# Who issues the loads of an expert's token rows: SyncE between the weights, or GpSimd on its own queue

## The chip, the cores and the metric

One core of one Trainium2 chip runs the whole program. The metric is the device time of one execution in microseconds (us), the median of a few runs.

## The reference

Two layers over 256 latent and 256 context tokens of width 1024: a convolution module in layer 0 and differential attention in layer 1, each followed by a mixture of 16 experts. The change lies in the mixture of experts, whose result is computed by this loop; each token has a non-zero gate for two experts:

```python
def _moe(h, router_w, router_b, w_gate, w_up, w_down):
    ...
    out = jnp.zeros_like(h)
    for e in range(N_EXPERTS):
        a = jax.nn.silu(h @ w_gate[e]) * (h @ w_up[e])
        out = out + gates[:, e:e + 1] * (a @ w_down[e])
    return out
```

`w_gate` and `w_up` are 1024 x 512 and `w_down` is 512 x 1024 for each expert, all in float32. Layer 0 sends 512 tokens through it (1024 pairs of token and expert), layer 1 the 256 latent tokens (512 pairs).

## The kernel before, in words

The kernel is written by hand, one instruction stream for each engine, tied together by semaphores. Each stream runs its instructions in the order in which they are written.

**Routing and scattering.** After the norm of a layer, TensorE turns the activations into rows and ScalarE copies them to `W` (`Wt`). VectorE works out for each token the two places of its row in a list sorted by expert (`slot`), and for each expert the place of its first row (`offI`). GpSimd then writes every token's row twice to the tensor `token_rows` in DRAM (`Hs`) with indirect DMAs (L532): eight of them in layer 0 and four in layer 1. Their landings are counted by the semaphore `scat`.

**The experts.** For expert e a block of up to M rows of the sorted list is loaded from `token_rows` into `hrow` (two buffers, the first part of the tile `UB`): M is 128 in layer 0 (512 KB) and 64 in layer 1 (256 KB). This is `load_rows`, L455 to L462. TensorE turns the rows (`rows`, L702, by the helper `turn`, L601) and VectorE copies the turned rows to `hT` (L1373). `gate_up` (L706, products of L684) multiplies by the gate and up weights, ScalarE and VectorE form the activation (L1042, L1391), `turned` (L723) turns it, and `down` (L728, products of L698) multiplies by the down weights. In layer 0 each of the two halves of 64 rows is computed only where the expert has that many rows. The result goes to `yrow` (in the tile `V`), and GpSimd scatters it to `expert_rows` in DRAM (`write`, L542 to L558). TensorE's order is `gate_up(e)`, `turned(e-1)`, `rows(e+1)`, `down(e-1)`.

**The weights.** An expert has three pieces of 2 MB (2048 KB): gate, up and down; piece n is piece n mod 3 of expert n div 3. There are eight slots for them: six in `ring`, and the tiles `W` and `H`, which hold activations before. SyncE issues all of them with `load_piece` (L448), in order, each after a wait for the last products that read its slot (`free`): for most gate pieces from piece 12 on that is a `down`, for the others a `gate_up`. Pieces 0 to 5 are loaded before the routing, piece 6 goes to `H` once the activations are turned, and piece 7 goes to `W` once the scatter has read it. Piece 8 must wait for `gate_up(0)`.

**Where the row loads stand before.** SyncE issues them too, between the weights, so that they travel on the same DMA queue (q1) in the order of issue: the rows of experts 0 and 1, then piece 7, the rows of expert 2, pieces 8 and 9, the rows of expert 3, and from there three pieces (L477) and one `load_rows(e + 3)` (L481). The last three pieces of that order are 45, 46 and 47, and the rows of expert 15 stand between 45 (its gate) and 46 (its up). A row load e of 2 or more waits until the rows of expert e-2, in the same buffer, are turned (`h_t`). GpSimd's own DMAs, the scatters and the writes of results, travel on q0.

Of the kernel before, what the change touches and what calls it, by code (L numbers as in the profile page):

```python
# [28 lines left out]
NTOK = SEQ + CTX  # L29
# [9 lines left out]
E = 16  # L39
# [42 lines left out]
TM = [P, P // 2]  # L82
# [99 lines left out]
def build(nc, a, out):  # L182
    with ExitStack() as ctx:
# [45 lines left out]
        offI = sb("offI", [P, 24], I32)  # L229
# [16 lines left out]
        hrow = UB[:, 0:2 * D].rearrange("p (b d) -> p b d", b=2)  # L246
# [15 lines left out]
        Hs = nc.dram_tensor("token_rows", (2 * NTOK + P, D), F32, kind="Internal").ap()  # L262
# [30 lines left out]
        hs_pad = sem("hs_pad")  # L293
# [38 lines left out]
        TL = [NT, SEQ // P]  # L332
# [92 lines left out]
        def _(sp):  # L425
# [17 lines left out]

            def experts(l):
                m = moes[l]
                M = TM[l]

                def load_piece(n):  # L448
                    e, k = divmod(n, 3)
                    key = ("moe", l, e, k)  # L450
                    free(key)
                    slot = PLACE[key][0]
                    sp.dma_start(slot_tile(slot), expert_srcs(l, e)[k]).then_inc(w_in[slot], 16)

                def load_rows(e):  # L455
                    r = sp.value_load(offI[0:1, e:e + 1], min_val=0, max_val=2 * NTOK)
                    if e < 2:
                        sp.wait_ge(m.scat, 32 * TL[l])
                        sp.wait_ge(hs_pad, 16)
                    else:  # L460
                        sp.wait_ge(m.h_t, 2 * (e - 1))
                    sp.dma_start(hrow[0:M, e % 2, :], Hs[bass.ds(r, M), :]).then_inc(m.h_in[e % 2], 16)  # L462

                for n in range(6):
                    load_piece(n)
                sp.wait_ge(m.route_p, 1)
                sp.wait_ge(m.rows_t, 2 * TL[l])
                load_piece(6)
                sp.wait_ge(m.slot_r, 1)
                load_rows(0)  # L470
                load_rows(1)
                load_piece(7)
                load_rows(2)
                n = 8
                for e in range(E):
                    for _ in range(2 if e == 0 else 3):
                        if n < 3 * E:  # L477
                            load_piece(n)
                            n += 1
                    if e + 3 < E:  # L480
                        load_rows(e + 3)  # L481
                sp.wait_ge(m.h_in[0], 16 * (E // 2))
                sp.wait_ge(m.h_in[1], 16 * (E // 2))

                sp.wait_ge(m.over_r, 1)
                n_over = sp.value_load(novI[0:1, 0:1], min_val=0, max_val=OVER)
                with sp.If(n_over > 0):
                    with sp.Fori(0, n_over) as j:
                        e = sp.value_load(ovI[0:1, 0, bass.ds(j, 1)], min_val=0, max_val=E - 1)
                        step_done(sp, m, j, "free")  # L490
                        for k, src in enumerate(expert_srcs(l, e)):
                            sp.dma_start(slot_tile(SETS[l][0][k]), src).then_inc(m.o_w, 16)
                    sp.wait_ge(m.end, 1)
                with sp.Else():
                    sp.nop()
# [22 lines left out]
        def _(pool):  # L518
# [6 lines left out]
            def experts(l):  # L525
                m = moes[l]
                T, M, NH = TL[l], TM[l], TM[l] // MH
                pool.wait_ge(m.slot_r, 1)
                for t in range(T):
                    pool.wait_ge(m.rows_c, 2 * (t + 1))  # L530
                    for k in range(2):
                        pool.indirect_dma_start(  # L532
                            Hs[:, :], bass.IndirectOffsetOnAxis(ap=slot[:, k * NT + t:k * NT + t + 1].bitcast(U32), axis=0),
                            Wt[:, t, :], None).then_inc(m.scat, 16)
                if l == 0:
                    pool.wait_ge(hs_pad, 16)
                for b in range(2):
                    pool.nop().then_inc(m.y_free, 1)
                pool.wait_ge(m.over_r, 1)
# [2 lines left out]
                def write(e):  # L542

                    def half(h):
                        pool.indirect_dma_start(Yhalf, bass.IndirectOffsetOnAxis(ap=wrow[:, e, h:h + 1].bitcast(U32), axis=0),  # L545
                                                y_part(e % 2, h), None).then_inc(m.y_out[e % 2], 16)

                    for s in m.y_c:
                        pool.wait_ge(s, e + 2)
                    half(0)  # L550
                    if NH == 2:
                        n = pool.value_load(numI[0:1, e:e + 1], min_val=0, max_val=2 * NTOK)
                        with pool.If(n > MH):
                            half(1)
                        with pool.Else():

                            at = 2 * NTOK + 2 * P + e % 2
                            pool.dma_start(Ys[at:at + 1, 0:QW], zrow[0:1, 0:QW]).then_inc(m.y_out[e % 2], 16)  # L558

                def written(e):  # L560

                    pool.wait_ge(m.y_out[e % 2], 16 * NH * (e // 2 + 1))
                    pool.nop().then_inc(m.y_free, 1)

                write(0)
                for e in range(1, E):
                    write(e)
                    written(e - 1)
                written(E - 1)
                n_over = pool.value_load(novI[0:1, 0:1], min_val=0, max_val=OVER)  # L570
                with pool.If(n_over > 0):
                    with pool.Fori(0, n_over) as j:
                        r = pool.value_load(ovI[0:1, 1, bass.ds(j, 1)], min_val=0, max_val=2 * NTOK)
# [1053 lines left out]
```

## Time and profile before

| | us |
|---|---|
| median of 3 runs (lowest to highest) | 1297.21 (1296.92 to 1299.64) |
| the profiled execution, its time | 1295.92 |
| its span | 1294.4 |
| granted clock of TensorE, mean of the span | 0.908 |
| TensorE busy | 1058.5 (82%) |
| VectorE, ScalarE, GpSimd busy | 423.3, 236.7, 71.4 |
| moved by DMA | 322.2 MB, 249 GB/s over the span |

The span is the profiled part of that execution, and 1.5 us lie around it. The mixture of experts of layer 0 runs from about 341 us (routing) to 700 us, its first expert from 380 us; that of layer 1 from about 966 us to 1278 us, its first expert from 996 us. In the profile, the idle time of an engine is put down to what ended last before the instruction that follows it. The DMA share is the mean busy share of the core's 16 DMA engines, and GB/s what they moved. The weights of the experts are 201 MB of the 322 MB.

### The profile page before, as it was taken

How to read it: one execution, taken by the hardware profiler on the slowest of the kernel's cores; microseconds unless marked ns; L12 is line 12 of the kernel's file. 1: busy time of each engine (PE TensorE's matmuls, PEld its weight loads, DVE VectorE, ACT ScalarE, POOL GpSimd, SP SyncE). 2: the span in 40 equal slices, each digit the busy share in tenths (PEclk: the TensorE clock that was granted, in tenths of full speed). 3: DMA queues.
4: the chain of work that ended last, by engine and by line, in shares of the span. 5: the costliest groups of instructions: out<-in, count | busy, mean ns of one | idle time of the engine just before them, and what ended most of it. 6: DMA issues, size and time to landing. Idle time of an engine off the chain costs nothing.

```text
span 1294.4 us, 11448 instructions
## 1 busy us (share of the span) xinstructions
PE 1058.5 (82%) x4282; PEld 491.3 (38%) x4282; DVE 423.3 (33%) x886; ACT 236.7 (18%) x442; POOL 71.4 (6%) x80
## 2 busy tenths in 40 slices
PE   4699999789729999989954899997783987777863
PEld 2344444334313433433322545444562333332322
DVE  0169999921241112221113312327314111110012
ACT  3311111141700000000003302214431000000003
POOL 1000000000020011100112000000001000000010
PEclk8799999699859999999986999999896988898896
DMA  8935768911276899999928311111035899999932
GB/s 310 391 118 184 270 256 309 408 83 65 73 298 258 345 411 378 402 422 426 398 92 321 134 65 66 65 65 66 1 130 219 343 405 401 388 385 387 387 136 98
DMA packets 66655, 322.20 MB, mean 249 GB/s; under 512 B 5370, under 2 KB 5699, under 8 KB 54306
## 3 DMA queue, kind: packets, MB, share of 16 engines
q1 hardware_dynamic: 57760, 296.76, 58.8%
q0 software_dynamic: 7008, 23.34, 4.7%
q10 hardware_dynamic: 1826, 1.27, 0.3%
q8 instruction: 40, 0.66, 0.2%
q14 instruction: 21, 0.17, 0.0%
HBM read 303.26 MB, written 18.09 MB: 248 GB/s over the span
## 4 chain that ended last, share of the span: by engine, by line
PE 49%; issue 21%; DVE 13%; DMA 9%; ACT 4%; POOL 3%; SPq 1%; POOLq 0%; ACTq 0%; PEldq 0%; DVEq 0%
PE ps L684 12%; DVE V L1497 11%; PE ps L884 6%; PE ps L698 6%; PE ps L859 4%; PE ps L880 4%; DMA UB<-token_rows 4%; PE ps L601 4%; PE ps L833 3%; PE ps L630 2%; PE ps L941 2%; DMA ring<-in_ada_w 2%; PE ps L921 1%; POOL expert_rows L545 1%; PE ps L641 1%
## 5 line engine op out<-in xcount | busy, mean ns | idle before, releaser
L684 PE MATMUL ps<-ring,UB 128*64 128x512 f32 x976 | 242.5, 601 | 7.1 <-DVE V L1391 3.1
L1497 DVE SCALAR_TENSOR_TENSOR V<-UB,cw,V 128x512 f32<-128x512 f32 x240 | 164.6, 745 | 2.1
L684 PEld LDWEIGHTS ps<-ring,UB 128*64 128x64 f32 x976 | 82.4, 139 | 150.8 <-issue 145.3
L1384 DVE COPY V<-ps 128x512 f32<-128x512 f32 (+1 forms) x32 | 17.9, 558 | 348.7 <-PE ps L601 348.7
L698 PE MATMUL ps<-ring,V 128*64 128x512 f32 x480 | 119.9, 650 | 1.4 <-issue 0.8
L601 PE MATMUL ps<-cst,UB 128*128 128x128 f32 x320 | 53.4, 314 | 82.7 <-DMA UB<-token_rows 76.7
L833 PE MATMUL ps<-H,ring 128*128 128x512 f32 x256 | 112.7, 600 | 6.1 <-ACT H L1019 6.1
L884 PE MATMUL ps<-H,ring 128*128 128x256 f32 (+1 forms) x256 | 88.5, 498 | 6.7 <-ACT H L1019 5.6
L1042 ACT ACTIVATE V<-ps 64x512 f32<-64x512 f32 x39 | 23.0, 590 | 331.6 <-PE ps L684 331.6
L601 PEld LDWEIGHTS ps<-cst,UB 128*128 128x128 f32 x320 | 44.1, 189 | 94.7 <-DMA UB<-token_rows 45.8
L833 PEld LDWEIGHTS ps<-H,ring 128*128 128x128 f32 x256 | 48.8, 192 | 66.1 <-issue 65.6
L684 PE MATMUL ps<-H,UB 128*64 128x512 f32 x160 | 70.1, 593 | 0.6 <-PE ps L698 0.4
L545 POOL DMA_INDIRECT expert_rows<-V,wrow x39 | 37.7, 967 | 523.4 <-ACT V L1053 384.2
L884 PEld LDWEIGHTS ps<-H,ring 128*128 128x128 f32 x256 | 47.9, 193 | 43.0 <-issue 36.0
L698 PEld LDWEIGHTS ps<-ring,V 128*64 128x64 f32 x480 | 36.9, 149 | 67.8 <-issue 66.0
L1373 DVE COPY UB<-ps 128x512 f32<-128x512 f32 (+1 forms) x64 | 34.1, 555 | 82.7 <-PE ps L601 81.4
L859 PE MATMUL ps<-H,ring 128*128 128x512 f32 x128 | 56.9, 607 | 4.9 <-ACT H L1105 4.9
L1053 ACT COPY V<-ps 128x512 f32<-128x512 f32 x32 | 18.7, 585 | 215.0 <-PE ps L698 215.0
L880 PE MATMUL ps<-ring,H 128*128 128x512 f32 x128 | 56.0, 593 | 0.8 <-ACT W L1139 0.8
L613 PE MATMUL ps<-ring,sc 128*32 128x512 f32 x288 | 42.9, 725 | 15.6 <-DMA ring<-in_ada_w 15.6
L601 PE MATMUL ps<-cst,W 128*128 128x128 f32 x80 | 15.9, 379 | 47.3 <-DVE W L1448 43.9
L684 PE MATMUL ps<-W,UB 128*64 128x512 f32 x112 | 49.2, 593 | 0.5 <-PE ps L698 0.4
(210 smaller groups left out, 962.8 us busy)
## 6 DMA issues: line engine op xcount, KB each, us to landing
ring<-in_moe_w_gate SPq DMA_DIRECT2D x26, 2048.0 KB, 21.8
ring<-in_moe_w_up SPq DMA_DIRECT2D x24, 2048.0 KB, 20.1
ring<-in_moe_w_down SPq DMA_DIRECT2D x24, 2048.0 KB, 20.7
ring<-in_ada_w SPq DMA_DIRECT2D x18, 2048.0 KB, 13.6
ring<-in_conv_pw_w SPq DMA_DIRECT2D x6, 2048.0 KB, 19.6
W<-in_ada_w SPq DMA_DIRECT2D x6, 2048.0 KB, 11.2
ring<-in_diff_w_qkv SPq DMA_DIRECT2D x6, 2048.0 KB, 14.4
H<-in_moe_w_gate SPq DMA_DIRECT2D x4, 2048.0 KB, 11.9
```

The lines of the kernel that those rows point to most:

```text
L545: pool.indirect_dma_start(Yhalf, bass.IndirectOffsetOnAxis(ap=wrow[:, e, h:h + 1].bitcast(U32), axis=0), y_part(e % 2, h), None).then_inc( ...
L601: return pe.transpose(out, in_, ident[0:n, 0:n])
L613: mm = pe.matmul(ps[q * QW:(q + 1) * QW, g % 2, :], sc[:, k, :], piece(key)[:, k, :], start=(r == 0), stop=(r == KC // QUADS - 1))
L630: mm = pe.matmul(ps[:, bank, c0:NTOK], mean, sq[:, k, c0:NTOK], start=(k == 0), stop=(k == KC - 1))
L684: mm = pe.matmul(dst, hT[:, b, k * P + h * MH:k * P + (h + 1) * MH], w[:, k, :], start=(k == 0), stop=(k == KC - 1))
L698: mm = pe.matmul(down_out(h)[c * MH:(c + 1) * MH, :], eaT[:, k * P + h * MH:k * P + (h + 1) * MH], down[:, k, c * 512:(c + 1) * 512], star ...
L833: mm = pe.matmul(ps[:, 3 + 2 * (j % 2) + h, :], w[:, k, (j % 4) * P:(j % 4 + 1) * P], H[:, k, :], start=(k == 0), stop=(k == KC - 1))
L859: mm = pe.matmul(ps[:, 4 + j % 4, :], piece(key)[:, k, (j % 4) * P:(j % 4 + 1) * P], H[:, k, :], start=(k == 0), stop=(k == KC - 1))
L880: mm = pe.matmul(ps[:, bank, :], H[:, k, g * P:(g + 1) * P], piece(key)[:, k, :], start=(k == 0), stop=(k == KC - 1))
L884: mm = pe.matmul(ps[:, bank, c0:NTOK], piece(key)[:, k, g * P:(g + 1) * P], H[:, k, c0:NTOK], start=(k == 0), stop=(k == KC - 1))
L1373: return v.tensor_copy(cols(hT[:, b, h * 512:(h + 1) * 512], 4), cols(ps[:, 5 + h, :], 4))
L1497: i = v.scalar_tensor_tensor(o, src, w, o, ALU.mult, ALU.add)
```

## The change

SyncE no longer issues the row loads; in each layer it waits once for the scatter and then issues pieces 7 to 47 in order. GpSimd issues the row loads, on q0. Those of experts 0 and 1 follow its scatters; those of 2 and 3 stand ahead of its loop over the experts, and in the loop `load_rows(e + 4)` stands ahead of `write(e)`. Their waits and their buffers are the same as before. The two waits of SyncE for the row loads at the end of a layer, and one wait of GpSimd for `hs_pad`, which the first row loads now hold, go away.

```diff
@@ -443,7 +443,6 @@
 
             def experts(l):
                 m = moes[l]
-                M = TM[l]
 
                 def load_piece(n):
                     e, k = divmod(n, 3)
@@ -452,35 +451,14 @@
                     slot = PLACE[key][0]
                     sp.dma_start(slot_tile(slot), expert_srcs(l, e)[k]).then_inc(w_in[slot], 16)
 
-                def load_rows(e):
-                    r = sp.value_load(offI[0:1, e:e + 1], min_val=0, max_val=2 * NTOK)
-                    if e < 2:
-                        sp.wait_ge(m.scat, 32 * TL[l])
-                        sp.wait_ge(hs_pad, 16)
-                    else:
-                        sp.wait_ge(m.h_t, 2 * (e - 1))
-                    sp.dma_start(hrow[0:M, e % 2, :], Hs[bass.ds(r, M), :]).then_inc(m.h_in[e % 2], 16)
-
                 for n in range(6):
                     load_piece(n)
                 sp.wait_ge(m.route_p, 1)
                 sp.wait_ge(m.rows_t, 2 * TL[l])
                 load_piece(6)
-                sp.wait_ge(m.slot_r, 1)
-                load_rows(0)
-                load_rows(1)
-                load_piece(7)
-                load_rows(2)
-                n = 8
-                for e in range(E):
-                    for _ in range(2 if e == 0 else 3):
-                        if n < 3 * E:
-                            load_piece(n)
-                            n += 1
-                    if e + 3 < E:
-                        load_rows(e + 3)
-                sp.wait_ge(m.h_in[0], 16 * (E // 2))
-                sp.wait_ge(m.h_in[1], 16 * (E // 2))
+                sp.wait_ge(m.scat, 32 * TL[l])
+                for n in range(7, 3 * E):
+                    load_piece(n)
 
                 sp.wait_ge(m.over_r, 1)
                 n_over = sp.value_load(novI[0:1, 0:1], min_val=0, max_val=OVER)
@@ -532,8 +510,18 @@
                         pool.indirect_dma_start(
                             Hs[:, :], bass.IndirectOffsetOnAxis(ap=slot[:, k * NT + t:k * NT + t + 1].bitcast(U32), axis=0),
                             Wt[:, t, :], None).then_inc(m.scat, 16)
-                if l == 0:
-                    pool.wait_ge(hs_pad, 16)
+
+                def load_rows(e):
+                    r = pool.value_load(offI[0:1, e:e + 1], min_val=0, max_val=2 * NTOK)
+                    if e < 2:
+                        pool.wait_ge(m.scat, 32 * T)
+                        pool.wait_ge(hs_pad, 16)
+                    else:
+                        pool.wait_ge(m.h_t, 2 * (e - 1))
+                    pool.dma_start(hrow[0:M, e % 2, :], Hs[bass.ds(r, M), :]).then_inc(m.h_in[e % 2], 16)
+
+                for e in range(2):
+                    load_rows(e)
                 for b in range(2):
                     pool.nop().then_inc(m.y_free, 1)
                 pool.wait_ge(m.over_r, 1)
@@ -562,10 +550,14 @@
                     pool.wait_ge(m.y_out[e % 2], 16 * NH * (e // 2 + 1))
                     pool.nop().then_inc(m.y_free, 1)
 
-                write(0)
-                for e in range(1, E):
+                load_rows(2)
+                load_rows(3)
+                for e in range(E):
+                    if e + 4 < E:
+                        load_rows(e + 4)
                     write(e)
-                    written(e - 1)
+                    if e:
+                        written(e - 1)
                 written(E - 1)
                 n_over = pool.value_load(novI[0:1, 0:1], min_val=0, max_val=OVER)
                 with pool.If(n_over > 0):
```

SyncE in layer 0, from piece 6 (its gate weights to `H`) on: before, with the token rows between the weights,

```order
L453 DMA H<-in_moe_w_gate 128x4096 [waits m0_rows_t,m0_route_p]
L456 TENSOR_LOAD offI [waits m0_slot_r]
L456 ISA x2
L462 ISA [waits hs_pad,m0_scat]
L462 DMA UB<-token_rows 128x1024
L456 TENSOR_LOAD offI
L456 ISA x2
L462 ISA [waits hs_pad,m0_scat]
L462 DMA UB<-token_rows 128x1024
L453 DMA W<-in_moe_w_up 128x4096 [waits ada_p]
```

and with the change:

```order
L452 DMA H<-in_moe_w_gate 128x4096 [waits m0_rows_t,m0_route_p]
L452 DMA W<-in_moe_w_up 128x4096 [waits ada_p,m0_scat]
L452 DMA ring<-in_moe_w_down 128x4096 [waits m0_gate_p1,m0_gate_p0]
L452 DMA ring<-in_moe_w_gate 128x4096 [waits m0_gate_p1,m0_gate_p0]
L452 DMA ring<-in_moe_w_up 128x4096 [waits m0_gate_p1,m0_gate_p0]
L452 DMA ring<-in_moe_w_down 128x4096 [waits m0_gate_p1,m0_gate_p0]
```

Piece 7, the up weights in `W`, stood behind the rows of experts 0 and 1 on SyncE's queue and now stands behind the scatter alone.

GpSimd in layer 0, from its last scatter to the write of the first result (`expert_rows<-V,wrow`), with the change; before, the write followed the scatter directly:

```order
L510 DMA token_rows<-W,slot 1152x1024
L515 TENSOR_LOAD offI
L515 ISA x2
L521 ISA [waits hs_pad,m0_scat]
L521 DMA UB<-token_rows 128x1024
...
L515 TENSOR_LOAD offI [waits m0_over_r]
L515 ISA x2
L521 ISA [waits m0_h_t]
L521 DMA UB<-token_rows 128x1024
...
L533 DMA expert_rows<-V,wrow 2564x512 [waits m0_y_c1,m0_y_c0]
```

The rows of experts 0 and 1 are issued behind GpSimd's scatters, and those of experts 2, 3 and 4 too stand ahead of the first write of a result.

## Rows read from the trace of the kernel before

**Rows 1.** The page, groups: busy us, mean ns | idle us before, releaser

```profile
L601 PE MATMUL ps<-cst,UB 128*128 128x128 f32 x320 | 53.4, 314 | 82.7 <-DMA UB<-token_rows 76.7
```

**Rows 2.** Waits of TensorE, 377 to 680 us: us in total, times, longest

```profile
PE ps L601 <- DMA UB<-token_rows: 23.2, 4, 19.6
```

**Rows 3.** The same view, 990 to 1262 us

```profile
PE ps L601 <- DMA UB<-token_rows: 53.6, 12, 14.0
```

**Rows 4.** Stretches: busy us of each engine, granted clock, DMA share, GB/s

```profile
440.00:480.00 40.00, 39.70 (x196) 16.82 (x194) 7.41 (x11) 2.94 (x5) 3.88 (x4) 1.00 0.96 385
560.00:600.00 40.00, 37.00 (x172) 15.53 (x170) 5.43 (x8) 2.94 (x5) 4.24 (x6) 0.96 1.01 423
600.00:640.00 40.00, 36.52 (x180) 14.92 (x178) 9.39 (x14) 3.53 (x6) 3.56 (x5) 1.00 1.00 425
1060.00:1100.00 40.00, 33.40 (x142) 12.79 (x140) 3.93 (x8) 2.94 (x5) 2.24 (x3) 0.88 1.01 405
1100.00:1140.00 40.00, 32.92 (x149) 12.65 (x145) 3.92 (x8) 2.35 (x4) 2.55 (x3) 0.91 1.01 388
1140.00:1180.00 40.00, 28.02 (x128) 11.86 (x127) 5.04 (x10) 2.94 (x5) 1.92 (x2) 0.90 1.01 386
1180.00:1220.00 40.00, 32.47 (x136) 13.40 (x136) 4.78 (x10) 2.35 (x4) 1.92 (x2) 0.84 1.01 393
```

**Rows 5.** The chain of waits, layer 0's start: start us, us, what

```profile
363.97 1.01 POOL token_rows L532
...
377.34 3.13 DMA UB<-token_rows
```

**Rows 6.** The same view, layer 1's start

```profile
991.91 3.71 DMA UB<-token_rows
```

**Rows 7.** Stretches in which the DMA engines run dry, columns as in rows 4

```profile
364.00:365.40 1.40, 0.00 (x0) 0.00 (x0) 1.17 (x7) 0.00 (x0) 1.10 (x2) 0.50 0.00 0
390.00:395.00 5.00, 5.00 (x26) 1.68 (x24) 0.00 (x0) 0.59 (x1) 0.00 (x0) 1.00 0.00 0
485.00:490.00 5.00, 5.00 (x27) 2.06 (x24) 0.00 (x0) 0.51 (x1) 0.00 (x0) 1.00 0.67 277
1000.00:1005.00 5.00, 5.00 (x22) 1.58 (x20) 0.00 (x0) 0.00 (x0) 0.00 (x0) 0.84 0.32 111
```

**Rows 8.** DMA issues of the whole span: KB each, us to landing

```profile
UB<-token_rows SPq DMA_DIRECT2D x16, 256.0 KB, 26.2
...
expert_rows<-V,wrow POOLq DMA_INDIRECT x39, 8.6
token_rows<-zrow POOLq DMA_DIRECT2D x1, 512.0 KB, 10.4
```

**Rows 9.** DMA queues, 250 to 251 us: packets, MB, share of 16 engines

```profile
q1 hardware_dynamic: 23, 0.31, 72.8%
q0 software_dynamic: 25, 0.10, 24.8%
```

**Rows 10.** The same view, 247 to 248 us

```profile
q1 hardware_dynamic: 25, 0.41, 96.2%
```

**Rows 11.** The same view, 993 to 994 us

```profile
q1 hardware_dynamic: 44, 0.18, 70.9%
```

**Rows 12.** TensorE in order of time, layer 0's end: start us, us, [idle before]

```profile
634.30 1.15 PE L601 MATMUL ps<-cst,UB 128*128 128x128 f32 x8 [1.24 <-DMA UB<-token_rows]
...
639.45 13.95 PE L684 MATMUL ps<-ring,UB 128*64 128x512 f32 x64 [0.41 <-PE ps L698]
```

**Rows 13.** The same view, layer 1's end

```profile
1214.96 1.97 PE L601 MATMUL ps<-cst,UB 128*128 128x128 f32 x8 [4.86 <-DMA UB<-token_rows]
...
1232.86 1.29 PE L601 MATMUL ps<-cst,UB 128*128 128x128 f32 x8 [3.22 <-DMA UB<-token_rows]
...
1239.07 7.03 PE L684 MATMUL ps<-ring,UB 128*64 128x512 f32 x32
```

**Rows 14.** A stretch behind an idle time, columns as in rows 4

```profile
1215.00:1220.00 5.00, 5.00 (x16) 2.54 (x18) 0.85 (x2) 0.00 (x0) 0.00 (x0) 0.50 1.01 429
```

## The prediction, made before the changed kernel ran

> **What bounds the kernel now.** I read the page first. Its costliest wait on a transfer is TensorE's for token rows: 76.7 us before the transposes of L601 [rows 1]. It looks as if 76.7 us were to be had by bringing the rows earlier. The waits by stage split it. Layer 0 has 23.2 us in 4 waits, of which 19.6 us are the first one, before anything of expert 0 can start [rows 2]; layer 1 has 53.6 us in 12, of which 14.0 us are the first [rows 3]. So 3.6 us and 39.6 us fall on later experts.
>
> The stretches say what those later waits are worth. In layer 0, from 440 to 480 us, TensorE is busy for 39.7 of 40 us at full clock: it is the bound. From 560 us on the 16 DMA engines are busy for their whole time and move 423 to 425 GB/s; in layer 1 they are busy throughout, with 386 to 405 GB/s [rows 4]. There the stream of weights is the bound, and a wait for rows is mostly a wait that would otherwise be one for the up weights, which stand next in the same queue. Rows that come earlier add no byte of bandwidth.
>
> The other place to read is each layer's start. In layer 0 the rows of expert 0 are issued at 377.34 us and land in 3.13 us [rows 5], in layer 1 at 991.91 us and in 3.71 us [rows 6]; TensorE stands still until they land. These two loads run on an empty queue, because SyncE issues piece 7 behind them. Piece 8 needs the slot that gate_up(0) reads, so the DMA engines run dry soon after: 0 GB/s from 390 to 395 us, 111 GB/s from 1000 to 1005 us, and still a share of only 0.67 at 485 to 490 us [rows 7]. A later start of gate_up(0) therefore moves the weights by as much, and nothing behind it makes that up.
>
> **The change, part by part.** (1) The row loads of experts 0 and 1 go from q1 to q0, and piece 7 (2 MB) no longer stands behind them on SyncE but is issued at the same moment, when the scatter has landed. Both queues start empty. The trace has a stretch with the same two kinds of packets side by side, GpSimd's write of 512 KB beside weights: in one microsecond 25 packets of q0 and 23 of q1 [rows 9], one of each in turn. A q1 packet (16 KB, one partition of a piece) takes 0.962 x 16 engines / 25 = 0.62 us of an engine [rows 10], a q0 packet of 4 KB 0.248 x 16 / 25 = 0.16 us [rows 9]. The first packet of a GpSimd DMA comes 1.4 us after its issue: the scatter issued at 363.97 us [rows 5] moves nothing before 365.4 us [rows 7]. Layer 0 has 128 rows, 8 packets for each engine, beside piece 7's 8. That gives 1.4 + 8 x (0.62 + 0.16) = 7.6 us instead of 3.13 us: **+4.5 us**. Layer 1 has 64 rows, 4 packets for each engine. They are dearer: 0.709 x 16 / 44 = 0.26 us each [rows 11]. That gives 1.4 + 4 x (0.62 + 0.26) = 4.9 us instead of 3.71 us: **+1.2 us**.
>
> Bounds: the rows could get through ahead of piece 7, which costs nothing (0 in both layers). Or they fare like GpSimd's DMAs amid a full stream: 10.4 us for the one of 512 KB and 8.6 us for the writes of results, 256 KB each like a row load of layer 1 [rows 8]. That is +7.3 and +4.9 us. I take the values by turns, because rows 9 show the same two packet sizes, and because the 10.4 us began behind a stream that was already deep, which piece 7 is not.
>
> The trace shows q0 and q1 one packet against one. The Trainium skill ("DMA: Bandwidth & Descriptors", Queues, rings and completion order) says that a DMA engine takes turns between its queues, draining a whole packet of some 9 to 17 descriptors from one before it switches. By that rule an engine that began with piece 7 would finish all its eight rows of it first: an estimate of 1.4 + 8 x 0.62 + 4 x 0.26 = 7.4 us in layer 1, 3.7 us later than before instead of 1.2, and no change in layer 0; the sum below would be 8.0.
>
> (2) The later row loads leave q1 as well. They are issued at the same event as before or earlier (the rows two experts back are turned) and are then free of the queue of weights: before, a load took 26.2 us in layer 1 [rows 8], because it stood behind the weights; on q0 I expect 8 to 10 us, against two experts until they are needed, over 30 us in layer 1 (17 us each, below). So the waits of rows 2 and 3 behind the first go, and what is late next is the up piece of the same expert. It stands one piece behind the rows: 2.1 MB at 425 GB/s is 4.9 us. In the stream's steady state this changes nothing, since the DMA engines are full before and after. It counts only once, at the last expert. In layer 0 the last rows land at 634.30 us, the up piece so by 639.2 us, and gate_up(15) starts at 639.45 [rows 12]: **-0.25 us**. In layer 1 it is 1232.86 + 5.0 = 1237.9 us against 1239.07 [rows 13]: **-1.2 us**.
>
> (3) TensorE now idles before gate_up instead of before the transposes. Behind an idle time of 4.86 us [rows 13] it got 0.50 of its clock, the lower of its two levels, for the next 5 us [rows 14], which costs 2.5 us of work; the wait of 1.24 us left the transposes at 1.15 us, full speed [rows 12]. Amid the stream this is hidden. Before the last gate_up of layer 1 it is not; since idle times there go long and short by turns, I take half: **+1.2 us**, bounds 0 and 2.5, the same upper bound in layer 0.
>
> (4) SyncE loses 32 loads of an offset and 32 DMA issues, GpSimd gains them. SyncE's pieces wait for slots, so that saves nothing. On GpSimd each load_rows(e + 4) waits for rows(e + 2) to be turned, which TensorE does before down(e); write(e) behind it needs down(e), so no result waits longer. written(e-1) waits for a write issued an expert ago. Zero: GpSimd's issue of under 1 us is covered by the products of an expert (gate_up alone 7.03 us [rows 13]).
>
> Sum: 4.5 + 1.2 - 0.25 - 1.2 + 1.2 = **+5.5 us**. On the profiled execution (span 1294.4, with 1.5 us around it 1295.9) that is 1301.4 us. The median of the runs lies 1.3 us above that execution, so I predict **1302.7 us**. This case's own range is -1.5 to +15.7 us from the bounds, 1295.7 to 1312.9. A measurement of this kernel tells about 0.2%, 2.6 us, from no change.
>
> **The rivals.**
>
> *The waits were real.* If the up weights had already landed whenever TensorE waited for rows, 3.6 + 39.6 us [rows 2, 3] would go: 1254 us. Against it stand DMA shares of 1.00 to 1.01 [rows 4]; weights cannot come sooner than the engines move them. Chance 0.04.
>
> *Row packets stop slowing the weights of layer 1 (faster than before).* The stream runs at 424 GB/s at the end of layer 0 and at 393 on the mean of four stretches of layer 1 [rows 4]. An expert there is 3 x 2.1 + 0.26 + 0.26 = 6.8 MB, which is 17.35 us at 393 and 16.08 at 424: 1.27 us lost for each. What differs from layer 0 is the row load of 64 partitions, whose packets of 4 KB take 0.26 us instead of 0.16 [rows 9, 11]. If in a queue of its own such a packet holds no weight packet up, 14 loads give 17.8 us back: 1302.7 - 17.8 = 1284.9 us. It beats the kernel before as soon as it saves more than 5.5 / 14 = 0.4 us for each load. For it: q0 beside q1 lost nothing in rows 9 (0.31 + 0.10 MB in one microsecond). Against it: the same bytes go to the same 64 partitions through the same 16 engines. Chance 0.16.
>
> The Trainium skill ("SBUF — State Buffer", Door 1: The DMA port swizzle) says that partitions 0 to 63 reach only half of the 16 ports. The slower packets of rows 11 agree with it; by this rule the loss is the same from either queue, and this rival gives nothing.
>
> *The rows slip through.* If GpSimd's packets are as early as piece 7's and an engine prefers them, (1) costs nothing and the sum is about -0.2 to +1: 1297.5 us, no measurable change. Against it: 1.4 us to the first packet, and rows 9. Chance 0.13.
>
> *q0 gets too full in layer 0.* An expert with both halves puts 8 row packets and 16 of results on each engine of q0; by turns with weights, at the price of a 4 KB packet, that is 24 x 0.78 = 18.7 us, against 13.95 us of its gate_up [rows 12] and its down. If rows come late where TensorE is the bound [rows 4], each microsecond costs one; at 1 us for each of the 7 such experts (39 result writes [rows 8] are 32 and 7) 1310 us. Chance 0.07.
>
> **How the numbers follow.** The forecast has 0.60, of which 0.57 is slower by over 0.2% and 0.03 within. The first rival gives 0.04 faster, the second 0.14 faster and 0.02 within, the third 0.10 within, 0.02 faster and 0.01 slower, the fourth 0.07 slower. Together: faster 0.20, same 0.15, slower 0.65. From 1293 to 1310 us the range leaves out the first rival (0.04), the fuller half of the second (0.09), and the ends of the forecast and of the fourth (0.07).
>
> **What would show it.** Right: the first row load lands some 7 to 8 us after its issue in layer 0 and 5 us in layer 1; TensorE's waits for token rows come down to these two, and waits for `in_moe_w_up` take their place in layer 1; the stretches of layer 1 stay at 386 to 405 GB/s; from the first products on layer 0 is shifted by 4 to 5 us. Wrong: a first landing under 4 us; stretches of layer 1 above 410 GB/s, which is the second rival; waits for rows in the middle of layer 0, which is the fourth.

## The result, and the profile after

The changed kernel takes **1307.97 us** (median of 5 runs, 1306.31 to 1309.43) against 1297.21 us (five runs, 1293.32 to 1299.64). The ratio is 1.007 with a 95% interval of 1.004 to 1.010: slower by 10.8 us, with the sign and inside the range of the forecast, and about twice its size. Three later comparisons put the kernel before at 1299.0, 1299.2 and 1297.9 us, so some 9 to 11 us is the effect to explain. The profiled execution took 1306.31 us, its span 1304.8 us.

The page's group of transposes and TensorE's waits in layer 0 (378 to 686 us) and layer 1 (998 to 1272 us) answer to [rows 1 to 3]. L593, L676 and L690 of the new listing are L601, L684 and L698 of the old one, L521 is GpSimd's row load.

```profile
L593 PE MATMUL ps<-cst,UB 128*128 128x128 f32 x320 | 46.6, 287 | 50.8 <-DMA UB<-token_rows 44.9
```
```profile
PE ps L593 <- DMA UB<-token_rows: 25.1, 1, 25.1
...
PE ps L676 <- DMA ring<-in_moe_w_up: 39.2, 9, 7.1
PE ps L593 <- DMA UB<-token_rows: 19.7, 1, 19.7
PE ps L676 <- DMA H<-in_moe_w_up: 1.5, 2, 1.0
```

The change did what it says: of the 16 waits for rows, 43.2 us of them behind the first two, only those two are left. But layer 1 now waits 39.2 us for the up weights in `ring`, and 41.7 us with those in `H` (1.5) and `W` (1.0), instead of 39.6 us for later rows; layer 0 waits 3.5 us for an up piece in `H` instead of 3.6 us for rows. The wait changed its name, and the two that are left grew, from 19.6 to 25.1 us and from 14.0 to 19.7 us.

The chain of waits at the starts of the layers (compare [rows 5, 6]) shows by how much:

```profile
373.79 4.34 DMA token_rows<-W,slot
...
378.86 8.12 DMA UB<-token_rows
...
995.75 3.81 DMA token_rows<-W,slot
...
1000.26 8.96 DMA UB<-token_rows
```

The last scatter lands at 378.13 us. GpSimd issues the load 0.73 us later (SyncE took 0.17 us), and it lands after 8.12 us, not 3.13: TensorE starts 8.85 us behind the scatter where it started 3.30. In layer 1 it is 9.66 us where it was 3.87. The queues in single microseconds, of layer 0's start (379 to 380, 382 to 383, 383 to 384, 386 to 387 us), show why. Columns: packets, MB, share of 16 engines.

```profile
q1 hardware_dynamic: 16, 0.26, 130.8%
...
q1 hardware_dynamic: 19, 0.31, 73.3%
q0 software_dynamic: 3, 0.01, 3.0%
...
q1 hardware_dynamic: 26, 0.43, 99.3%
q0 software_dynamic: 19, 0.08, 18.9%
...
q0 software_dynamic: 121, 0.43, 106.2%
```

Piece 7, issued by SyncE at 378.16 us, runs alone for almost 4 us. The first packets of rows come between 382 and 383 us; then the two queues go by turns, and when piece 7 is through, the rest of the rows runs alone. In layer 1 the first q0 packet comes between 1004 and 1005 us, 4 us after its issue too.

Layer 1's stream of weights did not become faster (stretches to be read against [rows 4]); only its last 20 us did, where the kernel before moved 398 and 383 GB/s (1217 to 1227 and 1227 to 1237 us):

```profile
1065.00:1105.00 40.00, 32.97 (x154) 13.68 (x152) 5.61 (x12) 2.95 (x5) 3.66 (x5) 0.91 1.01 402
1105.00:1145.00 40.00, 28.42 (x128) 11.02 (x124) 3.74 (x8) 2.94 (x5) 4.14 (x5) 0.91 1.01 390
1145.00:1185.00 40.00, 29.39 (x126) 11.57 (x128) 3.74 (x8) 2.36 (x4) 3.12 (x4) 0.85 1.01 400
...
1225.00:1245.00 20.00, 18.33 (x94) 7.70 (x90) 3.74 (x8) 2.34 (x4) 0.98 (x1) 1.00 1.01 430
```

### The profile page after: what moved, and what is told of

The parts are those of the page before. It is cut to its first block, busy times and chain, and to the rows that moved or that the text cites. A ratio compares the mean times of both kernels' runs of the same rounds, so it can differ in the third digit from the quotient of the medians.

```text
span 1304.8 us, 11446 instructions
## 1 busy us (share of the span) xinstructions
PE 1052.8 (81%) x4282; PEld 490.2 (38%) x4282; DVE 422.5 (32%) x886; ACT 236.8 (18%) x442; POOL 90.2 (7%) x112
## 3 DMA queue, kind: packets, MB, share of 16 engines
q10 hardware_dynamic: 1826, 1.27, 0.3%
## 4 chain that ended last, share of the span: by engine, by line
PE 54%; DMA 17%; DVE 13%; issue 9%; ACT 4%; POOL 2%; SPq 1%; POOLq 0%; ACTq 0%; DVEq 0%; PEldq 0%
PE ps L676 17%; DVE V L1489 11%; PE ps L876 6%; PE ps L690 6%; DMA H<-in_moe_w_up 5%; PE ps L851 4%; PE ps L872 4%; DMA ring<-in_moe_w_up 4%; PE ps L593 4%; PE ps L825 3%; PE ps L622 2%; PE ps L933 2%; DMA W<-in_moe_w_up 2%; DMA ring<-in_ada_w 2%; PE ps L913 1%
## 5 line engine op out<-in xcount | busy, mean ns | idle before, releaser
L676 PE MATMUL ps<-ring,UB 128*64 128x512 f32 x976 | 258.6, 635 | 50.3 <-DMA ring<-in_moe_w_up 38.8
L676 PEld LDWEIGHTS ps<-ring,UB 128*64 128x64 f32 x976 | 87.9, 146 | 205.3 <-issue 199.8
L690 PE MATMUL ps<-ring,V 128*64 128x512 f32 x480 | 108.3, 597 | 1.4 <-issue 0.8
L593 PE MATMUL ps<-cst,UB 128*128 128x128 f32 x320 | 46.6, 287 | 50.8 <-DMA UB<-token_rows 44.9
L676 PE MATMUL ps<-H,UB 128*64 128x512 f32 x160 | 71.9, 605 | 1.4 <-DMA W<-in_moe_w_up 1.0
L593 PEld LDWEIGHTS ps<-cst,UB 128*128 128x128 f32 x320 | 40.4, 186 | 60.2 <-issue 50.0
L690 PEld LDWEIGHTS ps<-ring,V 128*64 128x64 f32 x480 | 34.1, 136 | 57.6 <-issue 54.9
L593 PE MATMUL ps<-cst,W 128*128 128x128 f32 x80 | 16.9, 401 | 46.8 <-DVE W L1440 42.7
L1365 DVE COPY UB<-ps 128x512 f32<-128x512 f32 (+1 forms) x64 | 33.0, 554 | 53.6 <-PE ps L593 51.6
L676 PE MATMUL ps<-W,UB 128*64 128x512 f32 x112 | 49.2, 593 | 0.8 <-PE ps L690 0.4
```

What stands on the lines that cost most here:

```text
L593: return pe.transpose(out, in_, ident[0:n, 0:n])
L676: mm = pe.matmul(dst, hT[:, b, k * P + h * MH:k * P + (h + 1) * MH], w[:, k, :], start=(k == 0), stop=(k == KC - 1))
L690: mm = pe.matmul(down_out(h)[c * MH:(c + 1) * MH, :], eaT[:, k * P + h * MH:k * P + (h + 1) * MH], down[:, k, c * 512:(c + 1) * 512], star ...
L1365: return v.tensor_copy(cols(hT[:, b, h * 512:(h + 1) * 512], 4), cols(ps[:, 5 + h, :], 4))
```

## The stages of all kernels, side by side

Worked out from the chain and from the timeline of GpSimd of each profiled execution. "Start" is from the landing of a layer's last scatter to the landing of the first rows, "length" from the same landing to the issue of the layer's last result, "rate" the GB/s of the one window from 1040 to 1200 us. The stretch between the layers took 321.4 to 323.9 us in every kernel, the kernel before having the shortest (321.4, the change 323.3). The first scatter is issued at 364.0 us before and 364.9 in the change, and at 362.9 to 369.1 us in the others. Neither goes with an edit; a difference of one or two microseconds between two lengths is scatter too.

| kernel | start 0 | length 0 | start 1 | length 1 | rate | median us, ratio to before (95%) |
|---|---|---|---|---|---|---|
| before | 3.30 | 293.2 | 3.87 | 265.0 | 395 | 1297.21 |
| the change | 8.85 | 298.2 | 9.66 | 267.4 | 397 | 1307.97, 1.007 (1.004 to 1.010) |
| e2, piece 7 held | 4.32 | 294.5 | 4.14 | 261.2 | 400 | 1295.59, 0.997 (0.996 to 0.999) |
| e1, first two on SyncE | 3.37 | 291.8 | 3.44 | 261.4 | 393 | 1295.48, 0.998 (0.996 to 1.001) |
| e3, before, piece 7 first | 8.83 | 296.9 | 9.03 | 273.4 | 391 | 1309.13, 1.006 (1.004 to 1.009) |
| e4, before, loads left out | 3.44 | 294.4 | 3.62 | 237.4 | 429 | 1271.72, 0.978 (0.973 to 0.983) |
| e5, the change, the same | 8.71 | 299.0 | 10.00 | 243.7 | 429 | 1283.56, 0.990 (0.984 to 0.995) |
| e6, before, 128 rows | 3.53 | 291.0 | 3.57 | 252.5 | 428 | 1286.33, 0.990 (0.987 to 0.993) |
| e7, e1 and 128 rows | 3.52 | 294.6 | 3.36 | 254.3 | 428 | 1288.77, 0.992 (0.989 to 0.995) |
| e8, the change, 128 rows | 8.77 | 299.5 | 9.04 | 257.3 | 427 | 1296.94, 0.999 (0.996 to 1.002) |
| e9, e2 and 128 rows | 4.13 | 292.2 | 4.26 | 254.9 | 427 | 1286.35, 0.991 (0.988 to 0.994) |
| e10, before, half columns | 3.41 | 291.9 | 2.72 | 243.0 | 428 | 1278.81, 0.985 (0.982 to 0.988) |
| e11, partitions 0, 64 | 3.39 | 291.0 | 3.01 | 255.9 | 408 | 1287.26, 0.991 (0.988 to 0.994) |
| e12, partitions 0, 32 | 3.39 | 292.0 | 2.89 | 266.5 | 384 | 1299.11, 1.000 (0.997 to 1.002) |

## Experiments: the start of a layer

Theory: the change loses what it loses because piece 7 now starts ahead of the first rows. Rivals: a GpSimd load needs its 8 to 9 us anyway; or a later start is taken up by the layer and the loss comes from elsewhere.

**e2: the change, piece 7 held back.**

```diff
                 load_piece(6)
-                sp.wait_ge(m.scat, 32 * TL[l])
+                sp.wait_ge(m.h_in[0], 16)
                 for n in range(7, 3 * E):
```

> The change, but SyncE issues piece 7 only when the first token rows have landed, so that GpSimd's first load has the DMA engines alone. Theory A1 (the 8.1 and 9.0 us of the first load come from the stream of piece 7 that is started ahead of it): the load lands 3.2 to 3.8 us after GpSimd's issue, TensorE starts about 0.6 us later than before in each layer, piece 7 comes late to nobody (the DMA engines ran dry for 5 us behind piece 8), and the time is 1295 to 1299 us, about 10 us under the change. Rival A2 (GpSimd's load needs the 7 to 9 us by itself, for its issue on a software queue): it lands in 7 us or more even alone, TensorE starts as in the change or later, and the time is 1308 to 1312 us.

The chain of waits of e2 at the two starts:

```profile
378.45 3.60 DMA UB<-token_rows
...
996.47 3.44 DMA UB<-token_rows
```

A1 held, with a median of 1295.59 us. The same instruction on the same queue lands in 3.60 and 3.44 us when piece 7 is not there. Between 379 and 380 us 12 packets of q0 have moved, about 1 us after the issue, so the late first packet belongs to the stream beside it, not to GpSimd. Piece 7 is issued at 382.07 us, 4 us later than in the change, and this costs nothing. The 12 us between this kernel and the change are 3.6 in layer 0, 6.2 in layer 1 and scatter.

**e1: the first two row loads of each layer stay on SyncE, the others on GpSimd.**

```diff
-                sp.wait_ge(m.scat, 32 * TL[l])
+                sp.wait_ge(m.slot_r, 1)
+                for e in range(2):
+                    r = sp.value_load(offI[0:1, e:e + 1], min_val=0, max_val=2 * NTOK)
+                    sp.wait_ge(m.scat, 32 * TL[l])
+                    sp.wait_ge(hs_pad, 16)
+                    sp.dma_start(hrow[0:TM[l], e, :], Hs[bass.ds(r, TM[l]), :]).then_inc(m.h_first[e], 16)
                 for n in range(7, 3 * E):
```

> The change, but the loads of rows 0 and 1 of each layer stay with SyncE ahead of piece 7, as before; GpSimd issues the loads of rows 2 to 15. Theory A (what the change loses, it loses at the two first loads; the other 28 loads on GpSimd's queue only gain): TensorE starts each layer as before (3.1 to 3.7 us after SyncE's issue, no 8.1 and 9.0 us), the first waits for token_rows go from 25.1 and 19.7 us back to about 19.6 and 14.0, and the end comes 0.5 us (layer 0) and about 3.5 us (layer 1: +2.3 at the end against +5.8 at the start) before that of the kernel before: about 1293 us, ratio 0.997, 14 us under the change. Rival B (GpSimd's queue beside the weights costs by itself, or what lies between the layers costs the 3 us that the layers don't show): 1297 to 1303 us, with the starts as before. Rival C (layer 1's 3.5 us back are only the later start absorbed by a layer that waits for its weights): as the kernel before, 1296.5 to 1297.5.

The starts are those of before and layer 1 is 3.7 us shorter than before, as A has it (layer 0 is 1.4 us shorter, no more than scatter); the median of 1295.5 lies between A's 1293 and C's 1297. The later 28 loads cost nothing on GpSimd's queue. Whether the whole is faster than before the interval leaves open (0.996 to 1.001); the stage says that layer 1 is.

**e3: the kernel before, one queue, piece 7 issued ahead of rows 0 and 1.**

```diff
+                sp.wait_ge(m.scat, 32 * TL[l])
+                load_piece(7)
                 sp.wait_ge(m.slot_r, 1)
                 load_rows(0)
                 load_rows(1)
-                load_piece(7)
                 load_rows(2)
```

> The kernel before, all loads on SyncE's one queue, but piece 7 (2 MB) is issued ahead of the loads of rows 0 and 1 in each layer. It prices the order alone, with no second queue. Theory A (what counts at a layer's start is only whether the first rows have the DMA engines ahead of piece 7): the rows land behind the whole piece, 5 us (2 MB at 410 GB/s) later than before, about 8 to 9 us after the last scatter, as in the change; time 1302 to 1308 us (+5 in layer 0, +1 to +5 in layer 1). Rival (a later start of TensorE is taken up by the layer, whose end the weights set): within 2 us of the kernel before, 1296 to 1299 us, and the change's 10 us would come from elsewhere.

1309.13 us, 1 us above the upper end of the theory: with no second queue at all, the order alone makes the change's loss. Layer 1 became 8.4 us longer with a start that is 5.2 us later. In layer 0 it is the other way round, 3.7 us longer with a start that is 5.5 us later. I have no row that explains these differences; layer 1 has the most idle time before transposes of all kernels (61.9 us in 12 waits, against 53.6 [rows 3]).

## Experiments: what a row load costs the weights

**e4 and e5: layer 1 without the DMAs of the rows of experts 2 to 15**, in the kernel before and in the change (there with a semaphore of their own for TensorE's wait).

```diff
-                    sp.dma_start(hrow[0:M, e % 2, :], Hs[bass.ds(r, M), :]).then_inc(m.h_in[e % 2], 16)
+                    if l and e >= 2:
+                        sp.nop().then_inc(m.h_in[e % 2], 16)
+                    else:
+                        sp.dma_start(hrow[0:M, e % 2, :], Hs[bass.ds(r, M), :]).then_inc(m.h_in[e % 2], 16)
```

> The kernel before without the DMAs of layer 1's token rows 2 to 15 (that part is left out: 14 loads; TensorE multiplies older rows, the waits stay). It prices 14 loads of 256 KB on SyncE's queue. By bytes alone (256 KB at 423 GB/s, 0.62 us a load) layer 1 would be 8.7 us shorter, 256 us. Theory P (a load into 64 partitions costs what 1.9 to 2.2 us of weights cost): 26 to 31 us shorter, 234 to 239 us, time 1268 to 1272 us, unless TensorE's own work becomes the bound on the way there (some 14 to 15 us an expert: 240 us).

> The change without the DMAs of layer 1's token rows 2 to 15 (left out as in the run beside it). Its layer 1 against that of the change prices 14 loads on GpSimd's queue, and against the run beside it the later start alone. Theory A (a load on GpSimd's queue holds the weights up less than one on SyncE's, 0.25 us each): layer 1 becomes 3 to 4 us less shorter than in the run beside it, and ends 5 us later than there (the start's 5.8 us, not taken up): 1276 to 1279 us. Theory B (the loads cost the same; a start that is 5.8 us late is taken up down to 2.3 us by a layer that waits for its weights): both layers become shorter by the same, this one ending 2 us later than the one beside it: 1272 to 1275 us.

Two readings. First, with no row loads about, e5's layer 1 is 6.3 us longer than e4's, and its start is 6.4 us later: **a later start is passed on to the end in full**. Theory B, that it is taken up, is out for these two; the change against e1 (6.0 us longer, start 6.2 us later) and e2 (6.2 and 5.5 us) says the same. The rule is no exact one: below, e8 is 3.1 us longer than e7 with a start that is 5.7 us later, and 2.5 us longer than e9 with 4.8. Second, 14 loads cost 265.0 - 237.4 = 27.7 us on SyncE's queue, 1.98 us each, as theory P of e4 has it, and 267.4 - 243.7 = 23.7 us on GpSimd's, 1.69 us each: theory A's 0.25 us. Medians agree only roughly (e5 1283.6 us where A said 1276 to 1279; its four runs go from 1280.9 to 1291.0).

By bytes a load would cost 0.62 us. The three times as much is seen in single microseconds. The kernel before from 1100 to 1140 us, 40 slices of 1 us; its row loads were issued at 1099.9 and 1114.4 us:

```profile
DMA  9979899999999999998999997999999999999989
GB/s 410 475 315 291 295 434 238 401 401 442 426 410 442 426 442 426 393 492 365 434 373 377 287 266 209 393 426 442 442 393 475 393 426 459 410 393 426 360 209 381
```

The engines are busy for at least 70% of every slice (a digit is tenths) and for 90% or more of most, yet for 3 to 5 us at a time most slices move only 209 to 315 GB/s. The change has the same dips beside its own loads, the same view:

```profile
GB/s 479 418 406 475 426 410 475 365 274 328 295 311 324 500 426 406 442 426 377 475 426 410 475 426 410 475 426 410 459 328 324 262 295 365 373 414 430 422 475 410
```

So the load hardly becomes cheaper beside the weights on another queue: 395 GB/s in the kernel before, 397, 393 and 400 in the change, e1 and e2. The 3.5 to 4 us that GpSimd's queue gives back seem to lie at the stream's ends. In the kernel before, the loads stood in the queue 26.2 us [rows 8], and the last landed at 1232.86 us [rows 13], beside the last weights. In the change they land after 9.0 us, the last one was issued at 1207.43 us, and the last stretch runs at 430 GB/s. That this is one or two loads of 2 us, moved from the full stream to the gap behind piece 8, is read off these windows and was not tried by itself; in e2, whose stream moved 400 GB/s, a part may lie in the stream.

**e6: the kernel before, 128 rows into 128 partitions in layer 1.**

```diff
-                    sp.dma_start(hrow[0:M, e % 2, :], Hs[bass.ds(r, M), :]).then_inc(m.h_in[e % 2], 16)
+                    sp.dma_start(hrow[:, e % 2, :], Hs[bass.ds(r, P), :]).then_inc(m.h_in[e % 2], 16)
```

> The kernel before, but the token rows of layer 1 are loaded as 128 rows into 128 partitions (512 KB) and no longer as 64 rows into 64 partitions (256 KB); TensorE still uses the first 64. 16 loads, 14 of them beside the weights. Theory P (a load into half of the partitions takes only a part of the DMA engines' ways and holds the weights up for 1.9 us, where one of 512 KB into all of them takes 1.24 us at 423 GB/s): layer 1 becomes 14 x 0.65 = 9 us shorter, 1288 us, and the first load lands in 3.1 us, not 3.7. Rival (256 KB more cost their bytes, 0.62 us a load): 14 x 0.62 = 8.6 us longer, 1306 us. In between: within 3 us of before, both at once.

**Twice the bytes, 12.6 us less in layer 1**: 1286.33 us, ratio 0.990. The same 40 us of e6, with the dips gone:

```profile
GB/s 459 426 360 463 365 418 516 426 418 475 377 442 442 377 475 426 410 459 360 467 438 369 463 422 430 459 426 410 475 393 426 442 377 475 410 410 442 356 406 479
```

A load now costs (252.5 - 237.4) / 14 = 1.08 us where it cost 1.98. The gain was larger than the 9 us of the theory, because its price of before, 1.9 us a load, was about right and that of a full load, 1.24 us, too high. The first load landed in 3.41 us, where the theory had 3.1.

**e8, e7, e9: the same line in the change, in e1 and in e2.**

> The change, with 128 rows into 128 partitions in layer 1's loads. Theory A (the load's shape counts in whichever queue): layer 1 shorter than in the change by 6 to 10 us (some 0.5 to 0.7 us a load), 1298 to 1302 us, while the first load still lands 8 us after its issue, since piece 7 flows beside it. Rival (on GpSimd's queue packets go by turns with the weights' anyway, so that the shape changes nothing and its bytes count): 1308 to 1312 us.

> The first two row loads of each layer on SyncE ahead of piece 7, the others on GpSimd (as in the first experiment), and all of layer 1's loads with 128 rows into 128 partitions. Theory A (two effects that add up: 3.5 us that GpSimd's queue gives back in layer 1, and 12.6 us that the loads into all partitions give): layer 1, from the last scatter's landing to the issue of its last result, 249 us, and the time 1283 us. Theory B (both take the same thing away: weights held up by a load into 64 partitions, which on GpSimd's queue is spread out or stands at another time; with 128 partitions nothing is left of it): layer 1 252 us, time 1286 us as with 128 rows on SyncE's queue. Rival C (packets of GpSimd's queue cost by themselves): 255 us or more in layer 1, 1289 us.

> The change with both repairs: SyncE issues piece 7 only when GpSimd's first rows have landed, and layer 1's loads have 128 rows into 128 partitions. Theory: the two add up, -11 us for the start of the two layers, -10 us for layer 1's loads (1308 to 1287 us); layer 1 251 to 254 us. It should equal the kernel before with 128 rows (1286 us) within 3 us: with the loads' cost at 1.0 to 1.1 us on either queue there is nothing left that GpSimd's queue gives. Rival (GpSimd's queue gives layer 1 its 3.5 us whatever the loads' shape): 1282 to 1284 us.

In the change it takes 10.0 us off layer 1 (267.4 to 257.3): the shape of the load counts in whichever queue.

What is dear is seen where the two kinds of packets have a queue each, beside piece 7 at layer 1's start: the change from 1005 to 1006 us, with its 64 rows, then e8 from 1006 to 1007 us, with 128. Columns: packets, MB, share of 16 engines.

```profile
q1 hardware_dynamic: 17, 0.28, 87.0%
q0 software_dynamic: 20, 0.08, 24.4%
```
```profile
q1 hardware_dynamic: 21, 0.34, 80.2%
q0 software_dynamic: 22, 0.09, 21.9%
```

Beside rows for partitions 0 to 63 a weight packet takes 0.870 x 16 / 17 = 0.82 us, beside rows for all partitions 0.802 x 16 / 21 = 0.61 us. The row packets themselves differ less, 0.20 and 0.16 us. So the load slows the weights' own packets. As an estimate from these rows, by turns, 64 rows (4 for each engine) cost the weights 4 x (0.82 + 0.20 - 0.61) = 1.6 us and 128 rows 8 x 0.16 = 1.3 us, against 1.69 us measured in the change and (257.3 - 243.7) / 14 = 0.97 us in e8.

In e7 and e9 layer 1 is not shorter than in e6 (254.3 and 254.9 against 252.5), and the medians are 1288.8 and 1286.4 against 1286.3. Theory A of e7 (249 us, 1283 us) is out, and e9's median came as its theory has it (1287 us; its layer 1 is 0.9 us above the theory's 254): once a load is cheap, no gain from GpSimd's queue is left to see. Between B of e7 (252 us, 1286 us, the place of the load is worth nothing) and its rival C (255 us or more, 1289 us, packets of GpSimd's queue cost by themselves) e7 doesn't decide; its 254.3 and 1288.8 us lie nearer to C, within the scatter of B. e6, one line of the kernel before, is as fast as any kernel that computes the whole.

**e10, e11, e12: which property of the load.** e10 loads 128 rows of 512 columns and leaves the other half of each row out. e11 and e12 load the 64 rows as two DMAs of 32 and differ in where the second half goes; in e11 VectorE's copy of the turned rows also picks the columns of these partitions.

```diff
+                        sp.dma_start(hrow[:, e % 2, 0:512], Hs[bass.ds(r, P), 0:512]).then_inc(m.h_in[e % 2], 16)
```
```diff
+PARTS = [[0], [0, 64]]
...
+                    for i, p in enumerate(PARTS[l]):
+                        n = M // len(PARTS[l])
+                        sp.dma_start(hrow[p:p + n, e % 2, :], Hs[bass.ds(r + i * n, n), :]).then_inc(m.h_in[e % 2], 16)
```

> The kernel before, but layer 1's token rows are loaded as 128 rows of 512 columns into 128 partitions: again 256 KB, in pieces of 2 KB and no longer 4 KB (the other half of each row is left out, so layer 1's experts multiply older values there). So far a load of 256 KB into 64 partitions cost layer 1 (265.0 - 237.4)/14 = 2.0 us, and one of 512 KB into 128 partitions (252.5 - 237.4)/14 = 1.08 us. Theory P (a load costs its bytes, if it reaches all partitions): 0.5 to 0.6 us a load, layer 1 245 to 246 us, time 1278 to 1281 us. Rival (the number of pieces counts, 128 of them): as with 128 whole rows, 252.5 us and 1286 us. Rival (bytes of less than 4 KB at a time or 256 KB loads are slow in themselves): 260 us and more.

> The kernel before with the whole computation, but layer 1's 64 token rows are loaded with two DMAs of 32 rows (128 KB each), into partitions 0 to 31 and 64 to 95; VectorE picks the rows' columns out of the transposed tile. Same bytes, same 4 KB pieces, same 64 partitions in number as before. Theory P2 (what costs is that partitions 0 to 63 are reached by half of the DMA engines or ways; 0 to 31 with 64 to 95 are reached by all): 0.5 to 0.8 us a load where before it is 2.0, layer 1 245 to 249 us, time 1279 to 1283 us, and the fastest kernel so far. Rival (the cost is the number of partitions, 64, or a DMA of less than 512 KB): layer 1 265 us or more, 1297 to 1302 us.

> Control for the run beside it: the same two DMAs of 32 rows, into partitions 0 to 31 and 32 to 63, where the rows stand before. Theory P2: no gain, layer 1 265 to 268 us, time 1297 to 1301 us. If two short DMAs by themselves help (the cost is how one DMA of 64 rows is split over the DMA engines), it goes with the run beside it: 1279 to 1290 us.

The loads of e12 and e11 differ in nothing but the partitions of the second half, 32 to 63 or 64 to 95 (VectorE's copies take 423 and 424 ns), and layer 1 is 10.5 us apart (1.000 against 0.991), with 384 and 408 GB/s: 2.08 us a load against 1.33. So it matters which partitions a load goes to. But e11's load costs more than its theory has (0.5 to 0.8 us), and e10, the same 256 KB over all partitions, costs (243.0 - 237.4) / 14 = 0.40 us. Where the other 0.9 us of e11 comes from, the 4 KB pieces or that each of its DMAs still reaches only 32 partitions, stays open.

## Why the forecast had the sign right and half of the size

- **What bounds it** held: in layer 1 39.6 us of waits for rows turned into 41.7 us of waits for up weights, at 397 GB/s for 395.
- **(1) The start of layer 0** was forecast at +4.5 us and measured at +5.55: 8.12 us to land for 7.6, and 0.56 us for GpSimd's later issue, which the sum left out. The landing came out by luck in part: its picture, turns from the first packet on, was wrong here too, but with eight packets of each kind for an engine any order that ends with the rows gives 7.6 us.
- **(1) The start of layer 1** is the step that failed: +1.2 forecast, **+5.8** measured, beyond its upper bound of +4.9. Turns from the first packet on were wrong, and so was "Both queues start empty": piece 7 was issued 0.7 us ahead, and the first packet of rows came 4 us after its issue, where it takes about 1 us on idle engines (e2). From there on the turns were roughly one for one, 26 packets to 19 in layer 0 and 17 to 20 in layer 1. The second fault is the price of a turn: the weight packet in it took 0.82 us in layer 1, not 0.62, as the packets of e8 and the change show. Why the first row packet waits 4 us is not shown. The Trainium skill's rule ("DMA: Bandwidth & Descriptors", Queues, rings and completion order), a packet of some 9 to 17 descriptors from one queue before the next, gave 7.4 us for this landing, and 8.0 for the sum; the 8.96 us measured are nearer to it than to my 4.9. The single microseconds agree with neither alone: first none of q0, then turns of one.
- **(2) The end of the stream** was forecast at -1.2 us in layer 1. Its start grew by 5.8 us and its length by only 2.3, so **-3.5 us** came back, the clock's cost included; e1 and e2, without the late start, show -3.7 and -3.8. The term counted one up piece behind the last rows. That the rest is the loads that leave the full stream is the reading above, which no run tried by itself.
- **(3) The clock.** The last gate_up of the change took 8.78 us behind an idle time of 3.08 us, where it was 7.03 [rows 13]: 1.75 us. The granted clock was 0.62 in its first 4.5 us and 1.00 behind them, where the kernel before had 1.00 throughout.

```profile
1247.46 8.78 PE L676 MATMUL ps<-ring,UB 128*64 128x512 f32 x32 [3.08 <-DMA ring<-in_moe_w_up]
```

  In e2 it was 8.78 us too (clock 0.62 at first), in e1 7.09 (clock 1.00), each behind an idle time of 3.0 us. Half of the times was a fair guess (+1.2), and it is part of the -3.5 above.
- **(4) Issue** at zero held for the later loads; for the first it is the 0.56 us of (1).
- **Together**: +5.0 us in layer 0 and +2.3 in layer 1 is 7.3 of the 10.4 us between the two spans. The other 3.1 are 1.0 before the first scatter and 1.9 between the layers, where nothing was changed and where twelve other executions scatter by more, and 0.2 behind. Kernels with the early start average 292.5 us in layer 0 (8 of them), those with the change's late start 298.9 (3; with e3, which starts as late and takes 296.9, 298.4): 6.4 and 2.3 would be 8.7 us, near the 9 to 11 of the medians.
- **The rivals.** "Row packets stop slowing the weights" had the loss right (1.27 us an expert; e6 wins back 12.6 of its 17.8 us) and the cure wrong: in a queue of its own a row packet still held the weight packets up (0.82 us for 0.61), and the stream stayed at 393 to 400 GB/s; other partitions raised it. The Trainium skill's port rule ("SBUF — State Buffer", Door 1: The DMA port swizzle), by which partitions 0 to 63 reach only half of the 16 ports, pointed at the partitions, and e8 (10.0 us less in layer 1) and e11 against e12 (10.5 us less) agree with it. Neither the rows that slip through nor a q0 that is too full was seen: layer 0 has no wait for rows behind the first.

## What to carry to other kernels

A load that everything waits for should find the DMA engines free. An order of issue across two queues was not kept here: a 2 MB transfer started 0.7 us earlier on the other queue held the load up by 4.5 and 5.5 us (8.1 and 9.0 us to land against 3.6 and 3.4). Moving a wait to another operand of the same saturated stream gains nothing; look at the GB/s of the stretch, and where it dips while the engines stay busy, at which partitions the small transfers write. Here 128 rows loaded where 64 are needed made the kernel 1% faster.

## What the runs showed of the hardware that I had not expected

A DMA of 256 KB into partitions 0 to 63 beside a stream of weights cost 1.98 us of it, one of 512 KB into all 128 cost 1.08 us, and one of 256 KB into all 128 cost 0.40 us, less than its bytes at 423 GB/s (0.62 us). Beside rows for partitions 0 to 63 a weight packet of 16 KB took 0.82 us, beside rows for all partitions 0.61 us. A load on GpSimd's queue moved its first packet about 1 us after its issue on idle engines, and about 4 us after it beside a 2 MB transfer that SyncE had issued 0.7 us earlier.
